# Ring slots given to weight blocks by the block that leaves first, other PSUM banks for the pool products, and a new order for the first tiles of a hybrid encoder layer on eight cores

## The chip, the cores and the metric

The kernel runs on the 8 cores of one Trainium2 chip. Each core takes one prompt stream of 8192 frames and two sample streams of 32 frames, and the cores exchange nothing. The metric is the device time of one execution on the slowest core, in microseconds (us).

## The reference, cut to what matters

One layer, for both groups of streams with the same weights:

```
h = RMSNorm(x); z = h @ W_in          # 1024 -> 2560, columns [u | q | f | i | g]
mixer A: trailing mean of u over 2/4/8/16 frames minus u, per-group linear map, scale
mixer B: HGRN2 recurrence, 4 heads x 128, in chunks; per-head RMSNorm, SiLU gate
x += RMSNorm(concat(A, B) @ W_out)
x += RMSNorm((silu(h2 @ W_gate) * (h2 @ W_up)) @ W_down),  h2 = RMSNorm(x)   # 1024 -> 2816 -> 1024
```

All inputs and outputs are float32. The outputs are both y, the last 15 rows of u, and the final recurrent states.

## The kernel before, in words

**Tiles and items.** The prompt stream of a core is 16 tiles of 512 frames (t = 1 to 16), each of four sub-tiles of 128 frames (j = 0 to 3). The two sample streams together are tile 0, with 64 frames. One list of items, made by `plan` (line 347), gives the order of the work; each of the five engines walks through this one list and executes its part of each item, so an engine meets its own instructions in the list's order and waits there on semaphores. The items that matter here:

- N1S, N1R, N1C, N1T: the first norm of a sub-tile. Square and sum on ScalarE (line 998), the reciprocal root on GpSimd (lines 1322 and 1324), the scaling to bf16 `xn` on ScalarE (line 1004), the transposes on TensorE (line 797), and the copy from PSUM to actT on VectorE (line 1163). N2S, N2C and N2T do the same for the second norm (lines 1098, 1105, 797, 1163); N2T writes `actF`, which all gate and up products of the tile read.
- W(t, b, i): one unit of the input projection, 8 matmuls into one bank; b is q or f (line 808), or v, u or g (line 814). ScalarE takes it out of PSUM.
- GA, GM, GB: the gates of one head, on VectorE (a scan, a reciprocal at line 1198) and GpSimd.
- NK, A, P, S, O, Q, OS, OY, TL: the recurrence of one sub-tile. NK (line 850) and TL (line 914) are transposes on TensorE, A (line 861), P (line 878), O (line 889) and Q (line 903) small products there; S is the state update on VectorE (lines 1227 and 1230), which ScalarE copies to bf16 (line 1062); OY is on VectorE (line 1244).
- E(t, j): the pool product, u against a band matrix (lines 836 and 840; 827 and 829 for tile 0). ScalarE takes it out (lines 1045 and 1042).
- WPT and WF: the pool's linear map is folded into W_out once, on TensorE (lines 778 and 786) and ScalarE (line 989).
- F(t, j, half): the output product (line 924). FQ: its square sum on ScalarE (line 1091) and its copy to `fb` on VectorE (line 1258); FR: the residual sum on VectorE (line 1267).
- G and U (line 935), D (line 949): the gate, up and down products.

**Stages.** `plan_start` (line 152) lays out everything up to the first gate product: the projections of tile 1 and tile 0, then the recurrence of tile 1 as four groups of pieces (`subs`, one for each sub-tile), between whose pieces the lists `fill` (four lists of TensorE work, spread evenly over the pieces of the same sub-tile) and `extra` (tile 0's recurrence, the gates of tile 2, the folding) are placed; then the output products of tile 1 and tile 0. After that, `plan_a(p)` runs the gate and up products of tile p (for p = 1 those of tile 0 too) with the recurrence of tile p + 1 beside them, and `plan_b(p)` the output products of p + 1 and the down products of p with the input projection of p + 2.

**Weights.** Weights come as blocks of 1 MB in bf16, into a ring of `NSLOT` = 4 slots in SBUF. `place_blocks` (line 311) numbers the blocks by first use and puts the item that loads one into the list right behind the last use of the block that had its slot: block n goes to slot n % 4, where block n - 4 was. The first use of a block in the program is a load with a cast from float32, issued by GpSimd (item LC, lines 1350 to 1363); SyncE stores it as bf16 to HBM once (item ST, line 1436), and later loads take that copy (item LR, line 1448, SyncE). A load waits for the last matmul of the block before it in its slot, and for that block's store. The first blocks are, by number: 0 the f columns of W_in, 1 q, 2 v, 3 g, 4 u, 5 and 6 the halves of W_out, 7 to 17 the eleven gate/up blocks. In the list, the last uses of blocks 3 to 6 are: block 3 at W(2, g, 3), the last product before the gates; block 4 at W(2, u, 3); block 5 at F(0, 0, 0); block 6 at F(0, 0, 1). From block 7 on the last uses come in the order of the numbers.

**PSUM banks.** Eight banks. W units of tiles 0, 1 and 2 (but for the g units of tile 2, on banks 4 and 7) rotate over banks 0 to 2 (`rotation["W"] % early`; only banks 0 and 1 between O(0, 0) and OY(0, 0)). Bank 5 is shared by NK, TL, A and E of the first three tiles, by N1T of tiles 0 and 1, and N2T of the prompt tiles 1 and 2. A product that takes a bank waits until the one before it in that bank has been read.

The ends of the sub-tiles in the planned order that the change touches:

```python
    fill = [w_units(2, "f") + w_units(2, "q"), w_units(2, "v") + w_units(0, "u") + w_units(1, "u")[0:2],
            w_units(1, "u")[2:4] + [("E", 1, j) for j in range(4)], w_units(2, "u")]
```

## Time and profile before

| | us |
|---|---|
| runs shown, lowest and highest | 2871.01, 3383.61 |
| their median | 3127.31 |
| the profiled execution, device time | 2869.08 |
| its span, slowest core | 2867.5 |
| spans of the eight cores | 2863.9 to 2867.5 |
| matmuls busy in the span | 2779.5 (97%) |

The profiled execution is of the kind of the lowest run shown: its granted TensorE clock has a mean of 0.990 to 0.992 on all cores. The span is what the profile covers; 1.6 us of the device time lie around it. All readings are of the slowest core.

### The profile page before, as it was taken

How to read it: one execution, taken by the hardware profiler on the slowest of the kernel's cores; microseconds unless marked ns; L12 is line 12 of the kernel's file. 1: busy time of each engine (PE TensorE's matmuls, PEld its weight loads, DVE VectorE, ACT ScalarE, POOL GpSimd, SP SyncE). 2: the span in 40 equal slices, each digit the busy share in tenths (PEclk: the TensorE clock that was granted, in tenths of full speed). 3: DMA queues.
4: the chain of work that ended last, by engine and by line, in shares of the span. 5: the costliest groups of instructions: out<-in, count | busy, mean ns of one | idle time of the engine just before them, and what ended most of it. 6: DMA issues, size and time to landing. Idle time of an engine off the chain costs nothing.

```text
span 2867.5 us, 47227 instructions; the slowest of 8 cores (2863.9 to 2867.5 us)
## 1 busy us (share of the span) xinstructions
PE 2779.5 (97%) x15856; PEld 1286.6 (45%) x15856; DVE 1579.3 (55%) x2147; ACT 1137.2 (40%) x2418; POOL 433.1 (15%) x740
## 2 busy tenths in 40 slices
PE   6868999999999999999999999999999999999998
PEld 3334444444444444444444444444444444444443
DVE  5655455555556555555655556565555655565422
ACT  4534325343343434435343443534344252533311
POOL 2121111102111121111101111110211111020100
PEclk9889999999999999999999999999999999999999
DMA  9558885676766656676665657566566756756553
GB/s 212 112 123 209 191 242 166 190 207 169 222 164 214 180 171 209 169 224 174 203 186 158 226 160 235 157 196 203 161 215 177 226 158 185 212 153 203 161 176 114
DMA packets 258246, 531.60 MB, mean 185 GB/s; under 512 B 188141, under 2 KB 188589, under 8 KB 211034
## 3 DMA queue, kind: packets, MB, share of 16 engines
q1 hardware_dynamic: 244314, 469.47, 54.9%
q0 software_dynamic: 13696, 59.10, 8.5%
q8 instruction: 133, 2.18, 0.3%
q14 instruction: 103, 0.84, 0.1%
HBM read 450.41 MB, written 59.34 MB: 178 GB/s over the span
## 4 chain that ended last, share of the span: by engine, by line
PE 94%; DVE 2%; issue 1%; ACT 1%; DMA 1%; POOL 0%; DVEq 0%; SPq 0%; ACTq 0%; POOLq 0%
PE psum L935 43%; PE psum L949 21%; PE psum L814 11%; PE psum L808 8%; PE psum L924 8%; PE psum L878 1%; PE psum L903 1%; DMA ring<-w_gu 1%; PE psum L836 1%; PE psum L861 1%; PE psum L889 0%; PE psum L797 0%; DVE fb L1198 0%; DMA xb<-x 0%; DVE actF L1163 0%
## 5 line engine op out<-in xcount | busy, mean ns | idle before, releaser
L935 PE MATMUL psum<-actF,ring 128*128 128x512 bf16 x5632 | 1275.0, 380 | 19.8 <-DMA ring<-w_gu 15.3
L935 PEld LDWEIGHTS psum<-actF,ring 128*128 128x128 bf16 x5632 | 531.1, 98 | 634.3 <-issue 39.2
L949 PE MATMUL psum<-ring,hT 128*128 128x512 bf16 x2816 | 654.3, 379 | 0.0
L1280 DVE TENSOR_TENSOR hT<-sgate,psum 128x512 bf16<-128x512 bf16 x352 | 241.6, 687 | 526.6 <-PE psum L935 445.4
L949 PEld LDWEIGHTS psum<-ring,hT 128*128 128x128 bf16 x2816 | 274.9, 98 | 332.2 <-issue 2.1
L814 PE MATMUL psum<-ring,actT 128*128 128x512 bf16 x1440 | 341.7, 380 | 0.2
L1116 ACT ACTIVATE sgate<-psum 128x512 bf16<-128x512 f32 (+1 forms) x374 | 212.5, 569 | 323.9 <-PE psum L935 323.9
L1062 ACT ACTIVATE Sbf<-S 128x512 bf16<-128x512 f32 x248 | 155.9, 629 | 441.0 <-DVE S L1230 401.4
L1322 POOL TENSOR_SCALAR stat<-stat 128x1 f32<-128x1 f32 (+2 forms) x218 | 57.0, 261 | 1253.2 <-ACT junk L1070 722.9
L924 PE MATMUL psum<-ring,yT 128*128 128x512 bf16 x1024 | 224.3, 379 | 3.1 <-DVE yhg L1244 2.0
L808 PE MATMUL psum<-actT,ring 128*128 128x512 bf16 x960 | 226.3, 379 | 0.0
L814 PEld LDWEIGHTS psum<-ring,actT 128*128 128x128 bf16 x1440 | 140.6, 98 | 169.7 <-issue 2.8
L1198 DVE RECIPROCAL fb<-tE 128x512 f32<-128x512 f32 x56 | 187.5, 3347 | 5.9 <-DVE tE L1187 5.9
L1324 POOL TENSOR_TENSOR stat<-stat,cst 128x1 f32<-128x1 f32 (+2 forms) x218 | 182.8, 839 | 34.7 <-POOL stat L1322 3.1
L1230 DVE TENSOR_TENSOR S<-S,dec 128x512 f32<-128x512 f32 x248 | 171.7, 692 | 26.2 <-DVE S L1227 0.5
L1227 DVE TENSOR_TENSOR S<-S,psum 128x512 f32<-128x512 f32 x240 | 163.6, 682 | 30.3 <-ACT Sbf L1062 30.1
L924 PEld LDWEIGHTS psum<-ring,yT 128*128 128x128 bf16 x1024 | 100.0, 98 | 123.7 <-issue 3.8
L1152 DVE TENSOR_TENSOR actF<-actF,cst 128x1024 bf16<-128x1024 bf16 x56 | 76.9, 1392 | 137.2 <-DMA actF<-xn 137.2
L808 PEld LDWEIGHTS psum<-actT,ring 128*128 128x128 bf16 x960 | 93.6, 98 | 112.4
L1395 POOL TENSOR_TENSOR qf<-qf,tE 128x512 bf16<-128x512 bf16 x56 | 65.1, 1162 | 519.7 <-DVE tE L1187 519.7
L1258 DVE TENSOR_TENSOR fb<-psum,gpm_bc 128x1024 f32<-128x1024 f32 (+1 forms) x65 | 79.6, 1225 | 111.1 <-ACT junk L1091 111.1
L1124 ACT ACTIVATE junk<-psum 128x512 bf16<-128x512 f32 (+1 forms) x130 | 77.6, 597 | 132.6 <-PE psum L949 132.5
(173 smaller groups left out, 2126.0 us busy)
## 6 DMA issues: line engine op xcount, KB each, us to landing
ring<-wgu_s SPq DMA_DIRECT2D x165, 1024.0 KB, 6.9
ring<-win_s SPq DMA_DIRECT2D x70, 1024.0 KB, 7.8
ring<-wdn_s SPq DMA_DIRECT2D x60, 1024.0 KB, 6.5
xb<-x SPq DMA_DIRECT2D x64, 512.0 KB, 7.5
y<-xb POOLq DMA_DIRECT2D x64, 512.0 KB, 8.2
ring<-wout_s SPq DMA_DIRECT2D x30, 1024.0 KB, 7.2
ring<-wdn_s SPq DMA_DIRECT2D x30, 768.0 KB, 7.2
ring<-w_gu POOLq DMA_DIRECT2D x11, 1024.0 KB, 9.2
```

The costliest lines, as they stand in the source:

```text
L808: ins = h.matmul(bank(it)[:, 0:T], sv[:, kc, i * 128:(i + 1) * 128], aT[:, kc, 0:T], start=(kc == 0), stop=(kc == 7))
L814: ins = h.matmul(bank(it)[0:P, :], aT[:, kc, i * 128:i * 128 + P], sv[:, kc, :], start=(kc == 0), stop=(kc == 7))
L924: ins = h.matmul(bank(it)[0:P, :], yT_of(t)[:, kc, j * 128:j * 128 + P], sv[:, kc, :], start=(kc == 0), stop=(kc == 7))
L935: ins = h.matmul(bank(it)[:, 0:T], sv[:, 0 if k == "G" else 1, kc, lo:lo + 128], actF_of(t)[:, kc, 0:T], start=(kc == 0), stop=(kc == 7))
L949: ins = h.matmul(bank(key)[0:P, :], hT_of(t)[:, fc, j * 128:j * 128 + P], sv[:, f, :], start=(fc == 0), stop=(fc == NFC - 1))
L1062: h.activation(Sbf[g % 4][:, :, :], S_out(t, j, c), AF.Copy).then_inc(S["s_bf"], 1)
L1116: h.activation(sgate[:, g % 2, 0:T], bank(it)[:, 0:T], AF.Silu).then_inc(S["g_evac"], 1)
L1198: h.reciprocal(tE2[:, 0:T], E1[:, 0:T]).then_inc(S["gb_rec"], 1)
L1227: h.tensor_tensor(So, Si, bank(("P", t, j, c)).rearrange("p (h v) -> p h v", h=4), ALU.subtract).then_inc(S["s_sub"], 1)
L1230: h.tensor_tensor(So, So, dec_of(t)[:, :, cg:cg + 1].to_broadcast([128, 4, 128]), ALU.mult).then_inc(S["s_mul"], 1)
L1280: h.tensor_tensor(hT_of(t)[:, fc, 0:T], sgate[:, g % 2, 0:T], bank(it)[:, 0:T], ALU.mult).then_inc(S["u_hm"], 1)
L1324: h.tensor_tensor(stat_of(t)[0:P, out:out + n], stat_of(t)[0:P, e:e + n], mhalf[0:P, 0:n], ALU.pow).then_inc(osem, 1)
```

## The change

It does five things.

1. `place_blocks` no longer uses n % 4. A block takes the slot whose block has the earliest last use. It returns the slot of each block and the block that had the slot before, and all waits, loads and stores use these.
2. The pool products E of tiles 0 and 1 take a bank of the W rotation instead of bank 5.
3. The first-norm transposes of tile 1 take banks 4, 6, 7, 4 instead of bank 5.
4. The four `fill` lists are divided anew: the last q unit of tile 2 goes from the first sub-tile to the second, the first two u units of tile 1 from the second to the third, and the pool products of sub-tiles 2 and 3 from the third to the fourth.
5. The output products are ordered anew: F(1, 2) ahead of the g unit 1 of tile 2, F(0, 0) ahead of its unit 2; N2T(1, 0), N2T(1, 1) and N2C(1, 2) come later in the order.

```diff
-    fill = [w_units(2, "f") + w_units(2, "q"), w_units(2, "v") + w_units(0, "u") + w_units(1, "u")[0:2],
-            w_units(1, "u")[2:4] + [("E", 1, j) for j in range(4)], w_units(2, "u")]
+    wq, es = w_units(2, "q"), [("E", 1, j) for j in range(4)]
+    fill = [w_units(2, "f") + wq[0:3], wq[3:4] + w_units(2, "v") + w_units(0, "u"),
+            w_units(1, "u") + es[0:2], es[2:4] + w_units(2, "u")]
...
     out += [wg[0], ("OY", 1, 3), ("FR", 1, 0), ("F", 1, 1, 0), ("F", 1, 1, 1), ("FQ", 1, 1), ("N2S", 1, 0), ("TL", 1, 3)]
-    out += [wg[1], ("FR", 1, 1), ("N2C", 1, 0), ("F", 1, 2, 0), ("F", 1, 2, 1), ("FQ", 1, 2), ("N2S", 1, 1), ("N2T", 1, 0)]
-    out += [("FR", 1, 2), ("N2C", 1, 1), ("F", 1, 3, 0), ("F", 1, 3, 1), ("FQ", 1, 3), ("N2S", 1, 2), ("N2T", 1, 1)]
-    out += [wg[2], ("FR", 1, 3), ("N2C", 1, 2), ("F", 0, 0, 0), ("F", 0, 0, 1), ("FQ", 0, 0), ("N2S", 1, 3), ("N2T", 1, 2)]
-    out += [wg[3], ("N2C", 1, 3), ("FR", 0, 0), ("N2T", 1, 3), ("N2S", 0, 0), ("N2C", 0, 0)]
+    out += [("FR", 1, 1), ("F", 1, 2, 0), ("F", 1, 2, 1), ("FQ", 1, 2), ("N2C", 1, 0), ("N2S", 1, 1), wg[1]]
+    out += [("FR", 1, 2), ("N2C", 1, 1), ("F", 1, 3, 0), ("F", 1, 3, 1), ("FQ", 1, 3), ("N2S", 1, 2), ("N2T", 1, 0)]
+    out += [("F", 0, 0, 0), ("F", 0, 0, 1), ("FR", 1, 3), ("FQ", 0, 0), ("N2S", 1, 3), ("N2T", 1, 1), ("N2C", 1, 2)]
+    out += [wg[2], ("N2T", 1, 2), ("N2C", 1, 3), wg[3], ("FR", 0, 0), ("N2S", 0, 0), ("N2T", 1, 3), ("N2C", 0, 0)]
...
-    ins = {}
+    ins, slot_of, before, held = {}, [], [], {}
     for n, (key, rep) in enumerate(keys):
-        free = end[n - NSLOT] + 1 if n >= NSLOT else 0
+        s = n if n < NSLOT else min(range(NSLOT), key=lambda i: end[held[i]])
+        free = end[held[s]] + 1 if n >= NSLOT else 0
+        slot_of.append(s)
+        before.append(held.get(s))
+        held[s] = n
...
+        elif k == "E" and it[1] < 2:
+            put(rotation["W"] % early, it)
+            rotation["W"] += 1
...
-            put((4, 6, 7, 4)[it[2]] if k == "N1T" and it[1] == 2 else 4 if k == "A" and quad(it[1]) else 5, it)
+            put((4, 6, 7, 4)[it[2]] if k == "N1T" and it[1] > 0 else 4 if k == "A" and quad(it[1]) else 5, it)
...
-                s = n % NSLOT
+                s = slot_of[n]
                 sv = ring[s][:]
-                if n >= NSLOT:
-                    s_, v_ = done_of(ends[n - NSLOT])
+                if before[n] is not None:
+                    s_, v_ = done_of(ends[before[n]])
                     q.wait_ge(s_, v_)
```

The remaining lines of the diff put `slot_of[n]` and `before[n]` in the place of `n % NSLOT` and `n - NSLOT`.

## Rows read from the trace of the kernel before

**Rows 1.** Page, granted TensorE clock in 40 slices of the span

```profile
PEclk9889999999999999999999999999999999999999
```

**Rows 2.** Busy time by stretch: us, engines busy (instructions), PEclk, DMA share, GB/s

```profile
62.00:99.00 37.00, 34.33 (x255) 16.57 (x253) 24.16 (x49) 19.81 (x44) 6.20 (x15) 1.00 0.75 139
103.60:118.70 15.10, 6.96 (x77) 4.11 (x77) 11.20 (x23) 8.60 (x23) 0.69 (x2) 0.63 0.00 1
118.70:132.80 14.10, 13.06 (x82) 5.38 (x80) 8.95 (x16) 7.56 (x15) 0.74 (x2) 0.79 0.37 150
132.80:167.50 34.70, 27.38 (x148) 12.79 (x148) 17.91 (x18) 19.83 (x38) 11.56 (x26) 0.97 0.39 67
167.50:181.40 13.90, 0.00 (x0) 0.01 (x1) 0.00 (x0) 1.15 (x1) 1.36 (x3) 0.50 0.88 137
181.40:306.00 124.60, 107.23 (x936) 55.72 (x936) 67.53 (x109) 45.25 (x116) 15.19 (x24) 0.94 0.85 202
```

**Rows 3.** Waits of TensorE over the whole span: us in total, times, longest

```profile
PE psum L935 <- DMA ring<-w_gu: 15.3, 1, 15.3
...
PE psum L935 <- DVE fb L1304: 2.0, 2, 1.5
```

**Rows 4.** Timeline of GpSimd, cast loads from 130 us: start us, us

```profile
132.57 0.61 POOL L1352 DMA_DIRECT2D ring<-w_gu  x1 [13.36 <-PE psum L814]
159.14 0.61 POOL L1352 DMA_DIRECT2D ring<-w_gu  x1 [1.75 <-PE psum L924]
160.87 0.53 POOL L1352 DMA_DIRECT2D ring<-w_gu  x1 [1.12 <-PE psum L924]
163.81 0.60 POOL L1352 DMA_DIRECT2D ring<-w_gu  x1
194.43 0.62 POOL L1352 DMA_DIRECT2D ring<-w_gu  x1 [25.57 <-PE psum L935]
```

**Rows 5.** Tile ring, landing times of the loads issued at 159.1, 160.9, 163.8

```profile
DMA to landing us min/median/max: 8.9/8.9/8.9
...
DMA to landing us min/median/max: 14.0/14.0/14.0
...
DMA to landing us min/median/max: 17.4/17.4/17.4
```

**Rows 6.** Timeline, second norm of sub-tile 3 and the first gate product

```profile
160.41 1.02 ACT L1091 ACTIVATE junk<-psum 64x1024 bf16<-64x1024 f32 x1 [1.72 <-PE psum L924]
...
165.36 0.78 PE L797 MATMUL psum<-ident,xn 128*128 128x128 bf16 x8 [2.82 <-ACT xn L1105]
...
166.25 1.22 DVE L1163 TENSOR_TENSOR actF<-psum,cst 128x1024 bf16<-128x1024 bf16 x1 [1.01 <-PE psum L797]
...
181.42 9.38 PE L935 MATMUL psum<-actF,ring 128*128 128x512 bf16 x32 [15.28 <-DMA ring<-w_gu]
```

**Rows 7.** Timeline of the first-norm transposes and the first projection

```profile
15.70 1.01 PE L797 MATMUL psum<-ident,xn 128*128 128x128 bf16 x8 [1.48 <-DVE actF L1163]
...
23.17 9.99 PE L808 MATMUL psum<-actF,ring 128*128 128x512 bf16 x32 [1.48 <-DVE actF L1163]
```

**Rows 8.** Tile ring, landing time of the first load, issued at 11.7

```profile
DMA to landing us min/median/max: 10.4/10.4/10.4
```

**Rows 9.** Timeline, third sub-tile of tile 1's recurrence and the start of the fourth

```profile
107.45 0.46 PE L914 MATMUL psum<-ident,yhg 128*128 128x128 bf16 x4 [2.30 <-ACT aF_s L1042]
...
112.20 0.58 PE L850 MATMUL psum<-ident,nkT 128*128 128x128 bf16 x4 [1.18 <-ACT yT L1045]
...
115.15 0.69 DVE L1145 TENSOR_SCALAR gpf_bc<-gpf_bc 128x1024 f32<-128x1024 f32 x1
...
119.52 0.69 DVE L1208 TENSOR_TENSOR attm<-psum,cst 128x512 bf16<-128x512 f32 x1 [3.69 <-PE psum L861]
```

**Rows 10.** Timeline of TensorE, one u unit at the low and one at the high clock

```profile
119.82 3.59 PE L814 MATMUL psum<-ring,actT 128*128 128x512 bf16 x8
...
125.74 1.89 PE L814 MATMUL psum<-ring,actT 128*128 128x512 bf16 x8
```

More of the change, by code:

```diff
@@ L338, in place_blocks @@
         out.append(it)
-    return out, num, keys
+    return out, num, keys, slot_of, before
 def plan(NT):
@@ L473, in build_program @@
     psum = stack.enter_context(nc.psum_tensor("psum", [128, 8, 512], F32))
-    items, num, blocks = place_blocks(plan(NT))
+    items, num, blocks, slot_of, before = place_blocks(plan(NT))
     count, where = {}, {}
@@ L573, in build_program @@
         if it[0] == "LR":
-            slot_cnt[it[1] % NSLOT] += 1
-            slot_no[it[1]] = slot_cnt[it[1] % NSLOT]
+            slot_cnt[slot_of[it[1]]] += 1
+            slot_no[it[1]] = slot_cnt[slot_of[it[1]]]
         if it[0] == "LC":
-            cast_cnt[it[1] % NSLOT] += 1
-            cast_no[it[1]] = cast_cnt[it[1] % NSLOT]
+            cast_cnt[slot_of[it[1]]] += 1
+            cast_no[it[1]] = cast_cnt[slot_of[it[1]]]
         if it[0] == "ST":
-            store_cnt[it[1] % NSLOT] += 1
-            store_no[it[1]] = store_cnt[it[1] % NSLOT]
+            store_cnt[slot_of[it[1]]] += 1
+            store_no[it[1]] = store_cnt[slot_of[it[1]]]
     names = ["const_dve", "const_act", "const_pool", "const_zero", "wpt_full", "wpt_evac",
@@ L763, in weights @@
             if rep > 1:
-                q.wait_ge(ld_ring[n % NSLOT], 16 * slot_no[n])
-                return ring[n % NSLOT]
-            q.wait_ge(ld_cast[n % NSLOT], 16 * cast_no[n])
+                q.wait_ge(ld_ring[slot_of[n]], 16 * slot_no[n])
+                return ring[slot_of[n]]
+            q.wait_ge(ld_cast[slot_of[n]], 16 * cast_no[n])
             if key[0] == "wout":
                 q.wait_ge(S["fold_evac"], 4 * no("WF", key[1]))
-            return ring[n % NSLOT]
+            return ring[slot_of[n]]
         q.wait_ge(S["ld_ident"], 16)
@@ L985, in scalar_program @@
                 n = num[(("wout", it[1]), 1)]
-                sv = ring[n % NSLOT][:].rearrange("p (k n) -> p k n", k=8)
+                sv = ring[slot_of[n]][:].rearrange("p (k n) -> p k n", k=8)
                 for g in range(4):
@@ L1341, in gpsimd_program @@
                 key = blocks[n][0]
-                s = n % NSLOT
+                s = slot_of[n]
                 sv = ring[s][:]
-                if n >= NSLOT:
-                    s_, v_ = done_of(ends[n - NSLOT])
+                if before[n] is not None:
+                    s_, v_ = done_of(ends[before[n]])
                     q.wait_ge(s_, v_)
-                    if n - NSLOT in store_no:
-                        q.wait_ge(st_ring[s], 16 * store_no[n - NSLOT])
+                    if before[n] in store_no:
+                        q.wait_ge(st_ring[s], 16 * store_no[before[n]])
                 if key[0] == "win":
@@ L1431, in sync_program @@
                 key = blocks[n][0]
-                q.wait_ge(ld_cast[n % NSLOT], 16 * cast_no[n])
+                q.wait_ge(ld_cast[slot_of[n]], 16 * cast_no[n])
                 if key[0] == "wout":
@@ L1435, in sync_program @@
                 dst, ne = scratch(key)
-                h.dma_start(out=dst, in_=ring[n % NSLOT][:, 0:ne]).then_inc(st_ring[n % NSLOT], 16)
+                h.dma_start(out=dst, in_=ring[slot_of[n]][:, 0:ne]).then_inc(st_ring[slot_of[n]], 16)
             elif k == "LR":
@@ L1439, in sync_program @@
                 key = blocks[n][0]
-                s = n % NSLOT
-                s_, v_ = done_of(ends[n - NSLOT])
+                s = slot_of[n]
+                s_, v_ = done_of(ends[before[n]])
                 q.wait_ge(s_, v_)
-                if n - NSLOT in store_no:
-                    q.wait_ge(st_ring[s], 16 * store_no[n - NSLOT])
+                if before[n] in store_no:
+                    q.wait_ge(st_ring[s], 16 * store_no[before[n]])
                 n0 = num[(key, 1)]
-                q.wait_ge(st_ring[n0 % NSLOT], 16 * store_no[n0])
+                q.wait_ge(st_ring[slot_of[n0]], 16 * store_no[n0])
                 src, ne = scratch(key)
```

## The prediction

> **What bounds the kernel now.** I read the views from the coarse to the fine. The page's slices first: the granted TensorE clock is at nine tenths or more in 38 of the 40 slices and at eight tenths only in the second and the third, that is between 72 and 215 us [rows 1]. So whatever is not plain matmul time lies in the first 8% of the span. The waits of TensorE say the same in another way: over the whole span its largest wait is one single wait of 15.3 us, for a DMA that brings a gate/up block, and the next kind at the gate products behind it sums to 2.0 us in 2 waits [rows 3]. All that the change can touch is ahead of the gate products of tile 1, since from block 7 on the blocks are last used in the order of their numbers, and then the slot that is left first is the slot of block n - 4, as before. The steady stage of fifteen tiles keeps its order, its loads and its waits; I cost it at nothing.
>
> The stretches of the start are then what matters. From 62 to 99 us TensorE is busy 34.33 of 37.00 us: bound by matmuls. From 103.6 to 118.7 us it is busy 6.96 of 15.10 us with a mean granted clock of 0.63, while VectorE is busy 11.20: bound by the recurrence's chain. From 118.7 to 132.8 us it is busy 13.06 of 14.10 us, but at a mean clock of 0.79. From 132.8 to 167.5 us, the output products, 27.38 of 34.70 us. And from 167.5 to 181.4 us not one matmul runs and not one VectorE instruction [rows 2].
>
> Why that last hole: the second norm of sub-tile 3 is done when VectorE has written `actF`, at 166.25 + 1.22 = 167.47 us; the first gate product starts at 181.42 us, released by the ring [rows 6]. The load it waits for is block 7, issued by GpSimd at 163.81 us, behind the loads of blocks 9 and 10 at 159.14 and 160.87 us, while block 8 has been issued already at 132.57 us [rows 4]. Block 7 is bound to slot 3, whose block (g) is used last, and block 8 to slot 0, free 31 us earlier. The three late loads land 8.9, 14.0 and 17.4 us behind their issues, at 168.0, 174.9 and 181.2 us [rows 4, 5].
>
> **The change part by part.** All times are of the profiled execution, 2869.08 us for a span of 2867.5 us.
>
> *Slots.* At block 7 the slots hold blocks 4, 5, 6 and 3, and block 4 ends first. Block 7 gets slot 0 and its load goes to the place of block 8's: right behind W(2, u, 3), where GpSimd issued at 132.57 us and had nothing behind it in its queue for 5 us. Even with the worst landing seen, 17.4 us, it is there at 150 us. So the wait at the first gate product ends with `actF`: 181.4 - 167.5 = 13.9 us less [rows 2, 6]. Second, the matmuls behind the hole are slow: the first 32 take 9.38 us, where four units at the high clock take 4 x 1.73 = 6.9 us (8 matmuls last 1.89 us up to the last one's end, one start each 0.216 us) [rows 6, 10]; the hole had brought the granted clock to 0.50 [rows 2], the lower level of 1.2 GHz. Without the hole that is 9.4 - 6.9 = 2.5 us less; bounds 0, if the remaining gap ahead of the gates still lets the clock fall, and 2.5.
>
> What is late next: block 8 now follows block 5 and is issued behind F(0, 0, 0), block 9 behind F(0, 0, 1), block 10 behind W(2, g, 3). With the old times these are about 156, 157 and 163 us. Each gate/up block is used for 13.0 us at first (181.42 to the load behind its end at 194.43) [rows 4, 6]. Counting from a start of the gates at 165.5 us, block 8 is wanted at about 177, block 9 at 188, block 10 at 199 us. If they land as the three late ones did, one behind the other, it is about 165, 171 and 181 us: no wait. SyncE's stores help here: the store of block 7 waits only for its landing, so it goes out at about 141 us, and does not stand in SyncE's queue until 181 as now, with the stores of 8 to 10 behind it. From block 11 on every load waits for the same block and has the same distance as before.
>
> Here a rule of the Trainium skill bears on the terms. The rows show landings 6 to 7 us apart for three loads issued within 5 us [rows 4, 5], thus served one behind the other. The page DMA: Bandwidth & Descriptors, section Two DMAs through the same engine are not ordered, has descriptors of one queue start in order but says that nothing orders DMAs across the 16 engines. By the row the sum has no term for block 8; by a free mixing of three loads, block 8 would be complete only near the last one, and the sum would be some 2 us smaller. I go by the row.
>
> *Transposes of tile 1 on banks 4, 6, 7, 4.* Now each waits 1.48 us for VectorE to leave bank 5, and the first projection starts at 23.17 us [rows 7]. Without that the chain is VectorE's own 1.24 us for each sub-tile and ends about 2.0 us earlier, but the first weights land only at 11.66 + 10.4 = 22.1 us [rows 8]. Gain 1.0 us; bounds 0 (the load is as late) and 2.0 (it lands earlier with other traffic). What follows is fed from it until the next slack, so I count it once and in full.
>
> *Fill lists.* One unit of 8 matmuls leaves the first sub-tile, one net leaves the second (two go, one comes): 2 x 1.73 = 3.5 us out of a stretch in which TensorE is busy 34.33 of 37.00 us [rows 2]. I take 2.5, since 37.00 - 34.33 = 2.7 us of waiting there shows that the recurrence's chain is not far behind; bounds 0 and 3.5.
>
> The third sub-tile takes two units (3.5 us), which its idle 15.10 - 6.96 = 8.1 us hold. It is now a chain over bank 5: pool product, transpose, pool product, and so on, each waiting for ScalarE, which itself waits for the state update: 2.30 us, 1.18 us and five shorter ones [rows 9]. With the pool products off bank 5 and two of them gone, TensorE has some 13 us of work from 99.2 us on and no chain, and the next limit is VectorE, whose work for this sub-tile ends at 115.15 + 0.69 = 115.8 us and which then idles 3.69 us for the product A of the fourth sub-tile, starting on it at 119.52 us [rows 9]. So A's reader can start 119.5 - 115.8 = 3.7 us earlier; I take 3.7, bounds 1 (the W rotation has only two banks for a while, and ScalarE empties them in its own order) and 5.5 (if the two states that bound the order shrink too).
>
> The fourth sub-tile now starts at the low clock: its first unit lasts 3.59 us, one at the high clock 1.89 us [rows 10]. With TensorE busy through the third, the clock should not fall: 1.7 us for this unit, about 1.8 for the seven folding products and the small ones at half speed, less 1.0 us for the two pool products that have come in. Net 2.5; bounds 0 and 3.5.
>
> *Output products.* F(0, 0) comes ahead of g unit 2 and of two transposes. F(0, 0) and its square sum stand ahead of the last norm's square sum on ScalarE (the square sum of F(0, 0) starts at 160.41 us) [rows 6], so this norm chain begins 1.7 + about 1.6 (two transposes and their waits) = 3.3 us earlier. Against that, N2C(1, 2) now stands between N2S(1, 3) and N2C(1, 3), and g unit 3 ahead of N2T(1, 3): about 1.3 us more. Net 2.0; bounds 0 and 3.5.
>
> **Sum.** 13.9 + 2.5 + 1.0 + 2.5 + 3.7 + 2.5 + 2.0 = 28.1 us less: 2869.1 - 28.1 = 2841.0 us. That goes by the profiled execution, as does the lowest run shown (2871.01 us); the median of the two runs (3127.31 us) has a second run of 3383.61 us in it that no row here explains, and I do not scale by it.
>
> **The rivals.**
>
> *Only the hole goes.* The first stretches are held by VectorE and ScalarE in the order of the list, so the freed TensorE time turns into waiting. For it: VectorE is busy 11.20 of 15.10 us in the third sub-tile [rows 2]. Against it: its 3.69 us of idling are due to TensorE alone [rows 9]. Then 13.9 + 2.5 = 16.4 us go: 2852.7 us.
>
> *The next load takes the hole's place.* Blocks 8 to 10 come late and share the DMA engines with stores; if all three land with the last, at 163.3 + 17.4 = 180.7 us, the second gate/up block waits 4 us and the clock may fall again (2.5 us): 2847.5 us.
>
> *The change does not do what it says:* block 7's load keeps its place or its stall. Then only 11.7 us of the other parts go, 2857.4 us. Against it: W(2, u, 3) stands over 30 items ahead of W(2, g, 3) in the list, and nothing else uses slot 0 there.
>
> *Slower.* The gate stage of tile 1 (124.6 us for eleven blocks, 11.3 us each, DMA share 0.85) [rows 2] becomes bound by DMA, because it now starts with one block in the ring and three in flight, not with four landed or nearly so. Place: each load of blocks 8 to 17. Price: if a block costs the DMA engines its load at 17.4 us [rows 5] and its store at 9.0 us in a row, 26.4 us, ten blocks bring 10 x (26.4 - 11.3) = 151 us, less a lead of three blocks (34 us) = 117 us: 2958 us. It decides from where 10 x (d - 11.3) - 34 exceeds the 28 gained, at d = 17.5 us for load and store of one block. Against it: a DMA share of 0.85 with d at 11.3 us already, so d would have to grow by half with no byte added.
>
> **How the numbers follow.** The forecast has 0.76 (2841.0 us); only the hole 0.12; the next load 0.06; not as it says 0.02; slower than before 0.04, half of it by over 2%. The forecast's own bounds: the least of all terms is 13.9 + 0 + 0 + 0 + 1 + 0 + 0 = 14.9 us and the most 13.9 + 2.5 + 2.0 + 3.5 + 5.5 + 3.5 + 3.5 = 34.4 us, but not all at one end: 20 to 34 us, 2835 to 2849. With the repeat of an execution (2869.08 and 2871.01) and the two first rivals, the range is 2828 to 2856 us. Over 2% (57 us), about what a measurement of this kernel can tell from no change, is more than all terms together: 0.03 faster, 0.95 within, 0.02 slower.
>
> **What would show it right or wrong.** Right: in the waits, no row of the gate products for a DMA; the first gate product between 150 and 158 us, with `actF`; block 7 issued near 123 us and blocks 8 to 10 behind F(0, 0) and g unit 3; a granted clock above 0.9 from 99 us to the gates; the first projection near 22.2 us, released by the ring; the first down product earlier by the same 28 us, and every later stage as long as now. Wrong: a wait for the ring at the second or third gate/up block; a clock still falling in the third sub-tile, with VectorE still idle 3 us ahead of the fourth; a W unit that waits for ScalarE in the two-bank stretch.

## The result, and the profile after

Over 43 executions of the changed kernel the median is 2864.91 us, over 42 of the kernel before 2871.56 us; the ratio is 0.9949 (95% interval 0.9937 to 0.9962). The profiled execution took 2851.74 us with spans of 2845.2 to 2850.2 us, so 17.3 us less than the profiled one before (2869.08 us), where 28.1 us had been forecast. Some executions of either kernel have all four cores of one die up to 20% behind at a lower clock; the two medians contain them, while the ratios, the tables and the stages below leave every such execution, die or core out. Of the 32 executions of the changed kernel that remain, twenty take 2851.2 to 2854.9 us. In the other twelve the cores 4 and 5 take 2863 to 2867 us at a mean granted clock of 0.983 to 0.985, while none of the other six cores is over 2851.3 us. Both kinds together put the median of all 43 executions 13 us above the profiled one.

To see where the time went, the start of each stage was read from the timeline of each core, in the two profiled executions. The table has means over eight cores, in us.

| stage, from the first ... to the next | before | after | forecast | found |
|---|---|---|---|---|
| start to first projection | 23.4 | 22.8 | -1.0 | -0.6 |
| first projection to product A of the first sub-tile | 40.1 | 40.0 | 0 | -0.1 |
| first and second sub-tile | 18.3 + 16.9 | 15.6 + 19.1 | -2.5 | -0.6 |
| third sub-tile | 19.6 | 17.7 | -3.7 | -1.8 |
| fourth sub-tile, to the output products | 14.0 | 14.0 | -2.5 | 0 |
| output products to first gate product | 23.8 + 25.1 | 21.9 + 12.9 | -13.9 - 2.0 | -14.1 |
| gate stage, to the output products of tile 2 | 123.3 | 122.7 | -2.5 | -0.6 |
| the rest | 2561.4 | 2561.3 | 0 | -0.1 |
| span | 2866.0 | 2848.0 | -28.1 | -18.0 |

The page's slices of the granted clock are those of [rows 1] but for a third slice that has nine tenths now:

```profile
PEclk9899999999999999999999999999999999999999
```

The stretches of core 4, the slowest, cut at the stage starts; columns as in [rows 2]:

```profile
64.10:79.71 15.61, 14.14 (x101) 6.92 (x101) 11.69 (x25) 6.32 (x12) 1.51 (x5) 1.00 0.70 143
79.71:99.13 19.42, 16.03 (x125) 7.70 (x125) 11.48 (x23) 11.74 (x33) 4.64 (x10) 0.91 0.69 142
99.13:116.98 17.85, 12.68 (x111) 6.51 (x110) 14.74 (x28) 11.56 (x39) 3.40 (x6) 0.83 0.46 89
116.98:131.52 14.54, 13.22 (x96) 6.26 (x96) 8.95 (x16) 8.23 (x16) 0.50 (x1) 0.74 0.36 145
131.52:153.40 21.88, 19.78 (x99) 9.01 (x93) 8.56 (x10) 10.74 (x25) 6.91 (x13) 0.92 0.39 97
153.40:166.28 12.88, 8.70 (x57) 4.55 (x57) 9.35 (x8) 9.31 (x15) 5.21 (x12) 1.00 0.49 81
166.28:289.04 122.76, 103.46 (x926) 55.26 (x939) 67.69 (x109) 46.28 (x117) 17.42 (x29) 0.96 0.95 214
```

The hole [rows 2] is gone, but the clock is full in only two of these seven stretches. The waits of TensorE on the same core have no row of a gate product for a load any more [rows 3]. What matters below are four small waits; the first is new, and the third is as long as before:

```profile
PE psum L816 <- ACT hT L989: 2.2, 1, 2.2
PE psum L794 <- ACT ring L997: 2.0, 2, 1.0
PE psum L932 <- DVE yhg L1252: 2.0, 1, 2.0
...
PE psum L943 <- DVE actF L1171: 1.8, 1, 1.8
```

GpSimd's timeline shows the load of block 7 at 131.86 us, behind W(2, u, 3), and blocks 8 to 10 where the list has them [rows 4]; the three landing times belong to the first load, to the pair at 157.29 and to the one at 164.61 us [rows 5]:

```profile
131.86 0.61 POOL L1360 DMA_DIRECT2D ring<-w_gu  x1 [14.38 <-PE psum L822]
157.29 1.15 POOL L1360 DMA_DIRECT2D ring<-w_gu  x2
164.61 0.60 POOL L1360 DMA_DIRECT2D ring<-w_gu  x1 [3.18 <-PE psum L822]
```

```profile
DMA to landing us min/median/max: 9.5/9.5/9.5
...
DMA to landing us min/median/max: 10.5/14.2/17.8
...
DMA to landing us min/median/max: 20.6/20.6/20.6
```

Block 7 is there at 141.4 us, 25 us before its use. And the end of the last norm and the first gate product [rows 6], in the timelines of TensorE and VectorE:

```profile
163.83 0.61 PE L805 MATMUL psum<-ident,xn 128*128 128x128 bf16 x8
...
166.28 7.07 PE L943 MATMUL psum<-actF,ring 128*128 128x512 bf16 x32 [1.84 <-DVE actF L1171]
...
163.52 1.27 DVE L1275 SCALAR_TENSOR_TENSOR xs_sb<-fb,stat,xs_sb 64x1024 f32<-64x1024 f32 x1
164.71 1.21 DVE L1171 TENSOR_TENSOR actF<-psum,cst 128x1024 bf16<-128x1024 bf16 x1
```

The gates now wait 1.84 us, for `actF`, and the first 32 matmuls take 7.07 us on every core, where they took 8.5 to 9.4 us before (9.38 on the slowest core).

### The profile page after: what moved, and what is told of

Its sections match the earlier page's. It is cut to its first block, busy times and chain, and to the rows that moved or that the text cites. A ratio compares the mean times of both kernels' runs of the same rounds, so it can differ in the third digit from the quotient of the medians.

```text
span 2850.2 us, 46941 instructions; the slowest of 8 cores (2845.2 to 2850.2 us)
## 1 busy us (share of the span) xinstructions
PE 2756.1 (97%) x15553; PEld 1286.8 (45%) x15856; DVE 1578.9 (55%) x2147; ACT 1136.5 (40%) x2418; POOL 433.7 (15%) x740
## 4 chain that ended last, share of the span: by engine, by line
PE 93%; issue 2%; DVE 2%; ACT 1%; DMA 1%; POOL 1%; DVEq 0%; SPq 0%; ACTq 0%; POOLq 0%
PE psum L943 42%; PE psum L957 21%; PE psum L822 11%; PE psum L816 8%; PE psum L932 8%; PE psum L886 1%; PE psum L911 1%; PE psum L844 1%; PE psum L869 0%; PE psum L897 0%; DMA ring<-w_in 0%; POOL stat L1410 0%; DMA xb<-x 0%; DVE xb L1322 0%; DVE fb L1206 0%
## 5 line engine op out<-in xcount | busy, mean ns | idle before, releaser
L943 PE MATMUL psum<-actF,ring 128*128 128x512 bf16 x5467 | 1254.7, 380 | 20.1 <-issue 6.0
L1235 DVE TENSOR_TENSOR S<-S,psum 128x512 f32<-128x512 f32 x240 | 163.6, 682 | 30.3 <-ACT Sbf L1070 30.2
```

The costliest lines, as they stand in the source:

```text
L943: ins = h.matmul(bank(it)[:, 0:T], sv[:, 0 if k == "G" else 1, kc, lo:lo + 128], actF_of(t)[:, kc, 0:T], start=(kc == 0), stop=(kc == 7))
L1235: h.tensor_tensor(So, Si, bank(("P", t, j, c)).rearrange("p (h v) -> p h v", h=4), ALU.subtract).then_inc(S["s_sub"], 1)
```

## The experiments

Three things stood to be explained: the hole, which went as forecast; the four sub-tiles, which gave 2.4 us of the 8.7 forecast; and the output products and the gate stage, which gave under 1 us beside the hole, of 4.5 forecast. My theory was that the reordering itself made new waits, each small, and that the granted clock falls behind them. The rival was the one of the prediction, that only the hole goes because the first stretches are held by VectorE and ScalarE whatever TensorE does.

The ratios are to the kernel before on the same chip, with 95% intervals; the stages are means over the eight cores of the profile where no cores are named.

| run | executions that the ratio uses: number, lowest, median us | ratio |
|---|---|---|
| a_slots_only | 3, 2855.49, 2855.96 | 0.9947 (0.9927 to 0.9966) |
| b_all_but_slots | 6, 2868.01, 2868.86 | 0.9991 (0.9980 to 1.0003) |
| c_wpt_bank1 | 4, 2848.71, 2848.80 | 0.9922 (0.9905 to 0.9939) |
| d_old_outputs | 4, 2855.13, 2855.57 | 0.9945 (0.9925 to 0.9964) |
| e_gap_filled | 4, 2847.90, 2848.92 | 0.9918 (0.9903 to 0.9934) |
| f_fold_later | 3, 2845.00, 2845.64 | 0.9906 (0.9884 to 0.9927) |
| g_norm_first | 4, 2851.24, 2852.02 | 0.9929 (0.9913 to 0.9945) |
| i_pool_bank5 | 3, 2851.35, 2852.71 | 0.9930 (0.9913 to 0.9948) |
| after_again | 4, 2851.36, 2851.65 | 0.9930 (0.9916 to 0.9943) |
| j_fold_gap | 3, 2844.44, 2844.88 | 0.9909 (0.9894 to 0.9924) |
| m_unit_early | 0 | none |
| n_all_three | 2, 2845.00, 2845.20 | none |

**a_slots_only: the kernel before with the new choice of slots, and nothing else.**

> The kernel before with part 1 of the change alone (the slots). Theory (the slot does nearly all; the other four parts gain 2 to 4 us in places and lose it again to new waits and the low clock): the gate products start with actF at about 167.6 us, the first 32 matmuls of them last 7.1 us, and 13.9 + 2.4 = 16.3 us go: about 2852.8 us, within 2 us of the changed kernel's 2851.7. Rival (each part works, as in the prediction's sum, and the slot's part is what came out smaller): the slot alone gives 8 us or less, 2861 us or more.

Every stage up to F(0, 0) is as before. From there to the gates it takes 11.3 us instead of 25.1: 13.8 us less, against 13.9 forecast. Core 7, the last transposes of the norm, the first gate product, and the gate stage:

```profile
165.34 0.98 PE L801 MATMUL psum<-ident,xn 128*128 128x128 bf16 x8 [2.82 <-ACT xn L1109]
168.01 2.29 PE L939 MATMUL psum<-actF,ring 128*128 128x512 bf16 x5 [1.69 <-DVE actF L1167]
...
168.01:292.61 124.60, 107.04 (x936) 55.75 (x937) 67.74 (x109) 46.07 (x117) 16.02 (x26) 0.94 0.98 207
```

The wait is for `actF`. But the slow clock of the first gate products stays although the hole is gone. Five of them take 2.29 us here, for 1.24 us at the high clock, and the first 32 take 8.6 to 9.1 us on the eight cores. TensorE still waits 2.82 and 1.69 us ahead of them, and its granted clock is down before they start:

```profile
164.00:168.00 4.00, 0.98 (x8) 0.77 (x9) 2.43 (x3) 2.53 (x4) 1.57 (x4) 0.68 0.97 162
168.00:171.00 3.00, 2.99 (x8) 1.05 (x9) 0.00 (x0) 0.85 (x1) 0.83 (x2) 0.50 1.11 145
```

The gate stage lasts 122.7 to 124.6 us on the eight cores, as it did behind the hole (122.6 to 124.8). So the run takes 2856.0 us and not the 2852.8 us expected: its 13.9 us for the hole came, its 2.4 us for the clock did not. Slots alone carry 14 of the 18 us by which the mean span falls, and the other four parts about 4 us beside them.

**b_all_but_slots: the changed kernel with the old slots** (`s = n % NSLOT`).

> The changed kernel with slots n % 4 again (parts 2 to 5 of the change alone). Theory: the load of block 7 is again issued behind g unit 3, at about 164.6 us, and lands 17 us later, so the time is that of before within 1.5 us (2868 to 2871 us), with the waits of the changed kernel ahead of the gates (2.2 us for the folding's transpose bank, 1.5 us at a pool product). Rival (the other parts have a gain of their own that reaches the end): 2865 us or less.

The hole is back, with its old cause and slightly longer (15.3 us of waiting before), on core 4:

```profile
179.61 4.76 PE L943 MATMUL psum<-actF,ring 128*128 128x512 bf16 x11 [16.72 <-DMA ring<-w_gu]
```

The other four parts bring F(0, 0) 5.2 us forward and the gates 4.1 us (177.2 for 181.3 us, means), since the hole takes back 1.2 us. The mean span falls by 3.6 us and the time by 2.4 us; the interval of the ratio reaches 1. In the sum, 11.7 us had been set down for them.

**c_wpt_bank1: the folding's first product on another bank.** WPT has bank 0 whatever the rotation says, and the new `fill` list puts W(2, q, 3) right behind it.

```diff
         elif k == "WPT":
-            put(0, it)
+            put(1, it)
```

> The changed kernel with one number changed: the folding's transposes (WPT) take PSUM bank 1 in place of 0. Theory (q unit 3 of tile 2, moved behind them, takes the same bank 0 and waits for ScalarE's reading, and this wait also brings the low clock): the wait of 2.2 us at the q unit goes, its 8 matmuls last 1.9 us and not 2.5, the unit behind it 1.9 us and not 3.0; the second sub-tile ends some 3 to 4 us earlier, and 2 to 4 us of it reach the gates: 2848 to 2850 us. Rival (the recurrence's chain holds the stretch anyway): the wait goes but the third sub-tile starts as late, and the time is 2851 to 2853 us.

In the changed kernel's timelines (core 4, TensorE and ScalarE) the unit waits until ScalarE has read WPT's bank, and ScalarE does that only behind four square sums that stand ahead in its order:

```profile
82.63 2.81 PE L816 MATMUL psum<-actT,ring 128*128 128x512 bf16 x7 [2.20 <-ACT hT L989]
85.23 2.70 PE L822 MATMUL psum<-ring,actT 128*128 128x512 bf16 x8
...
81.32 1.16 ACT L989 ACTIVATE hT<-psum,cst 128x128 bf16<-128x128 bf16 x4
```

Behind that wait the next two units take 2.8 and 2.7 us instead of 1.9. With bank 1 the wait is 0.37 us and moves to the next unit, and the sub-tile has the full clock (core 4):

```profile
82.91 1.89 PE L822 MATMUL psum<-ring,actT 128*128 128x512 bf16 x8 [0.37 <-ACT hT L989]
...
79.99:96.08 16.09, 14.71 (x127) 7.18 (x124) 11.47 (x23) 11.63 (x33) 4.58 (x10) 1.00 0.81 170
```

The second sub-tile takes 16.1 us on all eight cores, for 19.1: most of the 3.0 us are the 2.2 us of wait, the rest slow matmuls. The mean span falls by 3.6 us. Against the kernel before, the first two sub-tiles then give 2.7 + 0.8 = 3.5 us, all that the forecast had as its upper bound; the clash of banks had hidden most of it.

One core shows what the clock is worth in the gate stage. Core 6 of this run has it at 1.00 throughout, the seven others at 0.96 or 0.97; core 6 and core 4:

```profile
160.17:278.27 118.10, 99.15 (x925) 53.75 (x938) 67.64 (x109) 46.23 (x117) 17.35 (x29) 1.00 0.99 219
...
163.33:285.94 122.61, 105.02 (x936) 55.14 (x937) 67.64 (x109) 46.27 (x117) 17.20 (x29) 0.96 0.96 215
```

The same instructions take 4.5 us less. That is more than the 2.5 us that the forecast wanted from this stage, and it lies where no wait was removed. It does not belong to this edit: in the second profile of the changed kernel (after_again) core 1 has the stage at 1.00 too, in 117.9 us, where the seven others take 122.5 to 122.7 us.

**d_old_outputs: the changed kernel with the old order of the output products** (the five lines of `plan_start` as before).

> The changed kernel with the old order of the output products (part 5 undone). Theory (the new order gains nothing, since ScalarE meets N2C(1, 2) and the g unit's reading between the last two norm steps): the gates start at 164 to 166 us as in the changed kernel, time within 1.5 us of its 2851.7. Rival, as the prediction had it (2.0 us for the new order): 2853.5 us or more.

From the first output product to the gates it takes 36.7 us, in the changed kernel 34.8: the new order is worth 2.0 us, the forecast's figure. The expected "no gain" was wrong, and the time is 3.9 us longer than the changed kernel's. The new order also keeps the clock up ahead of the gates: with the old one the first 32 gate matmuls take 8.8 to 9.0 us again. But the kernel before has the old order too, and needs, its hole set aside (a_slots_only), 35.1 us. The difference of 1.6 us between d and a, with one order, is the clock; core 3 of d, whose clock does not fall, takes 23.8 us from the first output product to F(0, 0), as a does. All three kernels wait 2.00 us for `yhg` ahead of F(1, 1, 1). Behind it the eight matmuls of a take 1.89 us on all cores, those of the changed kernel 2.75 us (core 4), and the clock of the four us is 0.57:

```profile
140.60 2.75 PE L932 MATMUL psum<-ring,yT 128*128 128x512 bf16 x8 [2.00 <-DVE yhg L1252]
...
141.00:145.00 4.00, 4.00 (x15) 1.77 (x14) 0.93 (x2) 1.41 (x3) 0.19 (x1) 0.57 0.64 262
```

and the same in a_slots_only, core 7:

```profile
141.84 1.89 PE L928 MATMUL psum<-ring,yT 128*128 128x512 bf16 x8 [2.00 <-DVE yhg L1248]
...
141.00:145.00 4.00, 3.16 (x18) 1.62 (x19) 1.88 (x4) 1.11 (x2) 0.00 (x0) 1.00 0.50 197
```

The fall came on none of 16 cores of the kernel before and a, on 8 of 8 of the changed kernel (6 of 8 in after_again), on 7 of 8 of b and of d. What sets it off in these and not in those I can't say; the wait is the same to 0.01 us. In the profiles of b, c, d and after_again the seven cores that keep the full clock here have 15.4 to 15.9 us in the fourth sub-tile, and the other 25 have 13.4 to 14.7 us, as if the low spell had come earlier there; but in i_pool_bank5 it is the other way round, so this is no rule.

**e_gap_filled: c, and g unit 1 of tile 2 put into that wait.**

```diff
-    ... ("F", 1, 1, 0), ("F", 1, 1, 1), ("FQ", 1, 1), ...
+    ... ("F", 1, 1, 0), wg[1], ("F", 1, 1, 1), ("FQ", 1, 1), ...
-    ... ("N2C", 1, 0), ("N2S", 1, 1), wg[1]]
+    ... ("N2C", 1, 0), ("N2S", 1, 1)]
```

> On top of the kernel with WPT on bank 1 (its fastest cores' mean 2844.5 us, 2848.8 us as timed): g unit 1 of tile 2 goes between F(1, 1, 0) and F(1, 1, 1), where TensorE waits 2.0 us for the state's readout. Theory (this wait is what lets the granted clock fall to 0.92 over the first output products in 13 of 16 cores, 1.7 us): the wait shrinks to 0.3 us, the clock stays at 1.00 over that stretch on all cores, and 1.7 + 1.7 = 3 to 3.4 us go: 2845.5 us. Rival (the clock falls there for what TensorE did before, not for this wait): 1.7 us go, the stretch keeps 0.92: 2847 us.

The wait shrinks to 0.28 us, the clock is 1.00 on all eight cores, and F(1, 0) to F(0, 0) takes 18.6 us for 20.2 to 21.9 in c. But the unit had covered VectorE's work on the last norms. F(0, 0) to the gates takes 14.6 us for 12.9, and on five cores the clock falls there. Core 4:

```profile
153.47 1.01 PE L805 MATMUL psum<-ident,xn 128*128 128x128 bf16 x8 [2.63 <-DVE actF L1171]
154.27 3.08 PE L822 MATMUL psum<-ring,actT 128*128 128x512 bf16 x8
```

The time is that of c, and not the 2845.5 us expected. Here the rival of the prediction is right for its stretch: the last norm is ready when VectorE and ScalarE are, and TensorE's time ahead of it is only a place for waiting.

**g_norm_first: c, with ScalarE's work on the last norm ahead of F(0, 0)'s square sum.**

```diff
-    out += [("F", 0, 0, 0), ("F", 0, 0, 1), ("FR", 1, 3), ("FQ", 0, 0), ("N2S", 1, 3), ("N2T", 1, 1), ("N2C", 1, 2)]
-    out += [wg[2], ("N2T", 1, 2), ("N2C", 1, 3), wg[3], ("FR", 0, 0), ...]
+    out += [("FR", 1, 3), ("N2S", 1, 3), ("F", 0, 0, 0), ("F", 0, 0, 1), ("N2T", 1, 1), ("N2C", 1, 2)]
+    out += [wg[2], ("N2T", 1, 2), ("N2C", 1, 3), ("FQ", 0, 0), wg[3], ("FR", 0, 0), ...]
```

> On top of WPT on bank 1: FR(1, 3) and N2S(1, 3) go ahead of F(0, 0), and the square sum FQ(0, 0) behind N2C(1, 3), so ScalarE does not wait for F(0, 0) with the last norm of the tile. Theory (the tail of 12.9 us from F(0, 0) to the first gate product is ScalarE's order, not TensorE's work): the tail shrinks to about 10.5 us, by 2.4: 2846.4 us. Rival (GpSimd's cast loads, which wait for F(0, 0) in its queue, or the banks of F(0, 0) hold the gates then): less than 1 us, 2848 us or more.

It is 3 us worse than c: 14.9 and 15.0 us from F(0, 0) to the gates on cores 0 and 4, for 12.9. VectorE's timeline of core 4 names the cause:

```profile
159.60 1.22 DVE L1266 TENSOR_TENSOR fb<-psum,gpm_bc 64x1024 f32<-64x1024 f32 x1 [0.50 <-ACT junk L1099]
160.99 1.28 DVE L1275 SCALAR_TENSOR_TENSOR xs_sb<-fb,stat,xs_sb 64x1024 f32<-64x1024 f32 x1 [0.17 <-DVE fb L1266]
162.19 1.21 DVE L1171 TENSOR_TENSOR actF<-psum,cst 128x1024 bf16<-128x1024 bf16 x1
```

The transposes of the last norm are done, but VectorE works through tile 0's two steps first, which now come late themselves, since their square sum does. In the changed kernel the first of these, `fb`, ran at 158.99 us, in an idle moment. I had cleared ScalarE's order and closed VectorE's.

**f_fold_later: c, and the folding of the output weights moved behind product A of the fourth sub-tile.**

```diff
-             (2, 7): [("GA", 2, 2)], (2, 8): [("WF", 0), ("GAIN",)], (3, 1): [("WF", 1)],
+             (2, 7): [("GA", 2, 2)], (2, 8): [("GAIN",)], (3, 0): [("WF", 0)], (3, 2): [("WF", 1)],
```

> On top of WPT on bank 1: the folding products WF(0) and WF(1) go behind the product A of the fourth sub-tile (from the end of the third). Theory (the third sub-tile ends late because A stands behind WF(0), which waits for ScalarE and runs at the low clock, 3.4 us, while VectorE idles 2 us): A starts 2 to 3 us earlier, third and fourth sub-tile together are 1.5 to 2.5 us shorter: 2846.5 us. Rival (the fourth sub-tile takes the same work and is as much longer): 2848.5 to 2849 us.

In c and in the changed kernel, A of the fourth sub-tile, for which VectorE idles, stands behind four 512-wide matmuls at the low clock, one of which waits 1.0 us for ScalarE. Without them the third sub-tile takes 14.9 us for 17.7, and the fourth is no longer for it (14.7 for 15.0). Core 4:

```profile
93.74:108.74 15.00, 11.05 (x108) 6.04 (x105) 13.09 (x26) 8.71 (x27) 2.68 (x4) 0.95 0.50 104
108.74:123.47 14.73, 14.09 (x104) 6.43 (x101) 10.50 (x19) 10.93 (x28) 1.21 (x2) 0.82 0.36 143
```

The executions take 2845.0, 2845.6 and 2849.3 us; in the last, which is the profiled one, core 5 starts its first projection only at 27.4 us, where the other seven start at 21.5 to 25.2 us.

**i_pool_bank5: c, with the pool products on bank 5 again.**

> On top of WPT on bank 1: the pool products of tiles 0 and 1 go back to bank 5 (part 2 undone). Theory (the banks are not what holds the third sub-tile; TensorE has used up its units by the middle and then follows VectorE's state updates): the third sub-tile stays at 17.8 us within 0.7, time within 1 us of 2848.8. Rival (the prediction's: the chain over bank 5 held it): third and fourth sub-tile 2 us or more longer, 2851 us or more.

The third sub-tile goes from 17.7 to 19.4 us (means), the mean span up by 3.1 us, of which 0.5 lie ahead of the first projection and 1.0 in the gate stage. The theory that the banks hold nothing here (within 0.7 us) was wrong; the chain over bank 5 is real, as on core 4:

```profile
102.19 0.38 PE L919 MATMUL psum<-ident,yhg 128*128 128x128 bf16 x4 [1.60 <-ACT aF_s L1047]
...
106.94 0.38 PE L855 MATMUL psum<-ident,nkT 128*128 128x128 bf16 x4 [2.16 <-ACT yT L1050]
```

It costs 1.6 us, less than half of the 3.7 us that the forecast hung on it.

**after_again: the changed kernel, unedited.**

> The changed kernel once more, unedited, to see whether cores 4 and 5 again take some 16 us longer than the others in part of its executions (2863 to 2867 us at a mean granted clock of 0.984, beside 2846 to 2851 us at 0.994), as they did in about a third of the runs with the result. Theory 'it belongs to this instruction stream': it shows here again, in one run in three, and in the profile, if it falls into it, as low spells of the clock in the steady tiles of those two cores; the undisturbed executions take 2851 to 2855 us. Rival 'it belongs to the chip or the day': no run here shows it, the median is 2852 to 2855 us and the ratio 0.993.

The four executions that the ratio uses took 2851.4 to 2851.8 us, and no pair of cores alone is 16 us behind. One execution of the kernel before on the same chip has such a pair: cores 6 and 7 at 2886.4 and 2885.5 us with a clock of 0.980, the six others at 2863.7 to 2870.8 us, 2887.91 us in all. So this slowdown is not the changed kernel's own. Why it came in so many of its 43 executions, and only on cores 4 and 5, stays open; no execution with it was profiled.

**j_fold_gap: e and f together.**

> Folding products on bank 1, folding of the output weights behind product A, and g unit 1 between the two halves of F(1, 1). Theory 'the savings of the third sub-tile and of the output products add up': first output product at 125.2 us, F(0, 0) at 143.9 us (18.6 us later, clock 1.00), but the gates wait for the last norm, so F(0, 0) to the gates is 14.6 us instead of 13.0 and the gates start at 158.5 us; time 2845 us, as with the folding moved alone (2845.0 to 2845.6), to 2 us less. Rival 'the tail is bound by VectorE and ScalarE alone': the gates start at 159.2 us as before, and the time stays at 2845.3 us. Rival 'moving work out of the tail saves its clock too': gates at 157.0 us and 2843 us.

On the four cores 0 to 3: third sub-tile 14.7 to 15.0, F to F(0, 0) 18.6, from there to the gates 14.5 to 14.8. The three executions take 2844.4, 2844.9 and 2847.5 us; the median is f's to within 1 us. Against the same cores of f, the output products give 2.0 us, and the tail (F(0, 0) to the gates) and the gate stage lose 1.7 us each: the savings of e's gap are lost here too.

**m_unit_early: f, and the first u unit of tile 2 moved into the third sub-tile's waits.**

```diff
-            w_units(1, "u") + es[0:2], es[2:4] + w_units(2, "u")]
+            w_units(1, "u") + es[0:2] + w_units(2, "u")[0:1], es[2:4] + w_units(2, "u")[1:4]]
```

> Folding products on bank 1, folding behind product A, and the first u unit of tile 2 moved from the fourth sub-tile's list to the end of the third's, where TensorE waits 1.5 us and 2.5 us for VectorE and ScalarE and the granted clock falls to 0.5. Theory 'the third sub-tile's chain is VectorE's and ScalarE's, the idle of TensorE free': the unit costs nothing there, the third stays at 15.0 us or loses the low clock (14.0), the fourth gets 1.7 us shorter (13.0): gates at 156.5 to 157.5 us, time 2842.5 to 2843.5 us. Rival 'TensorE's own order is the chain there': the third gets 1.7 us longer, the fourth 1.7 shorter, time as with the folding moved alone, 2845.3 us.

There is no ratio for this run, and its stages are read on cores 0 to 3 alone. On these the third sub-tile takes 16.7 to 17.5 us and the fourth 12.8 to 12.9, together 29.6 to 30.3, against 29.7 with f: the unit costs in the one what it saves in the other. The rival holds for these cores. Where the clock stays at 1.00 in both, as on core 0 of n_all_three below, they take 15.9 + 13.0 = 28.9 us.

**n_all_three: e, f and m together.**

> The four moves together (folding products on bank 1, folding behind product A, u unit 0 of tile 2 in the third sub-tile, g unit 1 between the halves of F(1, 1)). Theory 'each acts in its own stretch': third and fourth sub-tile together 1.7 us shorter than with the folding moved alone (28.0 instead of 29.7), F to F(0, 0) 18.6 us with the clock at 1.00, F(0, 0) to the gates 14.6: gates at 156.8 us, time 2843 us. Rival 'every later start is bound by the chain of VectorE': no more than with the folding moved alone, 2845.3 us.

Stages of core 0, third sub-tile, fourth, output products, tail:

```profile
96.08:111.97 15.89, 12.00 (x114) 6.38 (x113) 13.97 (x27) 9.10 (x28) 2.69 (x4) 1.00 0.48 99
111.97:124.95 12.98, 10.32 (x100) 5.15 (x95) 9.59 (x18) 10.57 (x27) 1.69 (x2) 1.00 0.40 163
124.95:143.30 18.35, 18.03 (x90) 8.23 (x91) 8.38 (x10) 10.19 (x24) 6.06 (x12) 1.00 0.45 116
143.30:157.80 14.50, 8.70 (x57) 4.55 (x57) 9.53 (x9) 9.86 (x15) 5.99 (x14) 1.00 0.46 75
```

The gates start at 157.4 us (mean), 24 us earlier than before; the mean span is 2840.3 us, the least of those read on all eight cores, 25.7 us under the kernel before. The two executions took 2845.0 and 2845.4 us, the figure of the rival and not the 2843 us expected; the slowest core (2843.5 us) has low spells that others have not. That is 27 us under the 2872.2 us median of the kernel before on the same chip, and 6.5 us under the changed kernel beside it (2851.7). f and j are as good to within 1 us; a difference among the three can't be told from so few executions.

## Why the prediction was wrong, by its steps

*Slots, 13.9 us: right.* Found 13.8 (a_slots_only), by the cause given: block 7 goes to slot 0, and the wait ends with `actF`. None of the loads behind it is waited for, and the rival that the next load takes the hole's place fell. Their landings, 10.5 to 20.6 us after the issue, again follow one another. By the Trainium skill's page DMA: Bandwidth & Descriptors, section Two DMAs through the same engine are not ordered, nothing orders DMAs across the 16 engines. The order seen here is that of the rows; one ordered trace does not contradict the rule. The 2 us that the prediction set down for a free mixing do not fit its own times, 180.7 us for the landing and 177 us for the first use, which give nearly 4.

*The clock behind the hole, 2.5 us: given to the wrong part, and the sum wrong.* The forecast tied it to the slots. With the slots alone the first 32 gate matmuls still take 8.6 to 9.1 us (a): the bound of 0, "if the remaining gap ahead of the gates still lets the clock fall", is what came. They take 7.07 us only where the new output order has filled that gap as well (changed kernel; d, without it, 8.8 to 9.0). Even then the gate stage gives only 0.6 us, 123.3 to 122.7. Cut into pieces of 15 us, its first has a granted clock of 0.84 to 0.90 on the eight cores before and of 1.00 after; but the piece from 90 to 105 us has 1.00 on six of eight cores before and 0.89 on all eight after. The two pieces on core 1, before and then after:

```profile
182.61:197.61 15.00, 13.56 (x88) 6.24 (x88) 5.61 (x6) 2.24 (x5) 2.67 (x4) 0.89 0.54 210
272.61:287.61 15.00, 12.16 (x144) 6.97 (x142) 10.78 (x22) 6.80 (x21) 1.21 (x2) 1.00 0.80 232
...
163.92:178.92 15.00, 12.64 (x90) 6.08 (x91) 7.21 (x9) 3.27 (x6) 5.66 (x9) 1.00 1.01 218
253.92:268.92 15.00, 12.85 (x118) 6.96 (x119) 10.69 (x20) 6.79 (x13) 1.21 (x2) 0.89 0.96 281
```

I had added up a local saving of the clock without a look at the stage's other low spells, where 4.5 us lie (c, core 6). What sets those off stays open.

*First norm, 1.0 us: nearly.* Found 0.6. On core 5 the transposes no longer wait for VectorE, and the first projection starts at 22.02 us behind 2.04 us of waiting for the first load, as forecast; other cores start at 21.3 to 23.9 us, as their load lands.

*Fill lists, 2.5 us: this step failed.* The first sub-tile gave 2.7 us, but the second lost 2.1. I counted units that leave and come, and did not look at which bank each stands behind. The prediction named the sign ("a W unit that waits for ScalarE") for the two-bank stretch; it came ahead of that stretch, at WPT's bank. Price of the clash: 3.0 us (c).

*Third sub-tile, 3.7 us: mis-sized.* Found 1.8, of which the pool's banks are 1.6 (i). VectorE did idle for A; but A stands behind WF(0) in the list, which the forecast left out: 2.8 us (f). The clock still fell, to 0.83.

*Fourth sub-tile, 2.5 us: failed.* Found nothing. The condition "with TensorE busy through the third, the clock should not fall" was false: the units of the third are used up some 9 us before its end. How much of the 2.5 us the clock is worth shows within the changed kernel: on the four cores with 0.88 the fourth takes 13.4 to 13.5 us, on the four with 0.74 it takes 14.5 to 14.7.

*Output order, 2.0 us: right in itself, and mostly lost.* Found 2.0 against the old order (d), but only 0.3 against the kernel before with its hole set aside (34.8 for 35.1 us), since the clock falls behind a wait that is as old as the kernel.

*The gates between 150 and 158 us:* 164.0. *Block 7 issued near 123 us:* 131.9, in the place given, because the stretches ahead gave so little. *A granted clock above 0.9 from 99 us to the gates:* 0.83 and 0.74 in the third and fourth sub-tile of core 4. *Every later stage as long as now:* right, 2561.3 us.

*The range, 2828 to 2856 us.* The profiled execution and those of its kind lie in it; the median of all 43 executions, 2864.91 us, lies above it. The forecast took one profiled execution for all and set nothing down for executions in which some cores have a lower clock. That cores 4 and 5 are 16 us behind in twelve of 32 executions was not foreseen, and its cause stays open.

The prediction also read one thing wrong that changes no term: behind the hole it names 2.0 us in 2 waits as the next kind at the gate products. The same view has 3.7 us in 6 waits for VectorE's `hT` and 3.6 us in 3 for ScalarE's `sgate` there.

The rival "only the hole goes" had the time right to 1 us (2852.7 against 2851.7 profiled), and that was luck. It had 13.9 us for the hole and 2.5 us for the clock and nothing for the rest; the runs have 13.8 us for the hole and some 4 us from the other four parts together. And it said that VectorE and ScalarE hold the first stretches, while c and f free 3.0 and 2.8 us there by another bank and another place for TensorE's work. It holds only for the tail (e, g). The kernel without these clashes (n), which has four moves more than the one forecast, takes 2845.0 us, still 4 us over 2841.0.

## What to carry to other kernels

When a unit of filler work is moved, look up what held its new PSUM bank last and where the readout of that stands on its engine; counting busy time doesn't show it. When a critical product is said to be late, list everything ahead of it in its engine's order, small one-time work above all. And treat savings of the granted clock as unsafe until a whole stage has been compared: what was saved at one place (the slow first gate products, the wait at F(1, 1, 1)) was paid at the next.

## What the runs showed of the hardware that was not expected

The granted clock does not follow the program alone. One and the same wait of 2.00 us is followed by a clock of 1.00 in one kernel and 0.57 in another, and eight cores with the same instructions differ: 118.1 us and 122.6 us for one gate stage (c), 15.0 and 14.5 us for one sub-tile (f, cores 4 and 5). The unedited changed kernel shows both on one core: core 1 takes 122.7 us for the gate stage in the first profile and 117.9 us in the second. By these figures, and as an estimate, the span of a core can't be forecast to better than some 5 us from the waits, and the time is that of the slowest of eight. Second, a pair of cores can be 16 us behind the other six in either kernel, at a mean clock lower by 0.01 (0.984 for 0.994, and 0.980 for 0.991).
